# Decoder layer (sparse attention, RWKV-7, MoE): the input projection in plain fp32 instead of three rounded products

## The chip, the cores and the metric

The kernel runs on one core of a Trainium2 chip. The metric is device time in microseconds (us) of one execution. The engines of a core are TensorE (PE; its weight loads are listed apart as PEld), VectorE (DVE), ScalarE (ACT), GpSimd (POOL) and SyncE (SP), which here issues most DMAs. SBUF is the working memory (128 partitions), PSUM the eight accumulator banks of 128 x 512 fp32. TensorE's clock has two levels in what follows, 1.2 and 2.4 GHz, shown as a granted clock of 0.50 and 1.00.

## The reference, cut to what matters

```python
xn = rms_norm(h, norm1_w[l])                    # (512 tokens, 1024)
z = xn @ w_in[l]                                # 1024 x 3496, float32
att_cols, rw_cols = z[..., :D_ATT_COLS], z[..., D_ATT_COLS:]
q, k, v, iq, ik, iw = _split_cols(att_cols, ATT_COL_SIZES)   # 512, 512, 512, 256, 32, 8
q = partial_rotary(rms_norm(q.reshape(...), q_norm_w[l]), positions)
k = partial_rotary(rms_norm(k.reshape(...), k_norm_w[l]), positions)
iq = partial_rotary(iq.reshape(...), positions)
ik = partial_rotary(ik, positions)
att = dsa_sparse_attention(q, k, v, iq, ik, iw)  # each query keeps 128 causal keys by an index score
rw_cols = token_shift(rw_cols, rwkv_mu[l])       # z + mu * (z[t-1] - z[t])
r, kr, vr, wd, ad, gd = _split_cols(rw_cols, RWKV_COL_SIZES) # 3 x 512, 32, 32, 64
rw = rwkv7_time_mix(...)
h = h + jnp.concatenate([att, rw]) @ w_out[l]
h = h + moe_ffn(rms_norm(h, norm2_w[l]), ...)    # top 4 of 32 experts
```

The index score of query t and key s is sum over 8 heads of w[t,h] * relu(iq[t,h] . ik[s]). All arrays are float32; there is one layer.

## The kernel before

The program is a sequence of stages, each a block that all engines leave together: constants, `project`, `attention`, `rwkv` (which also computes the output product), `route`, `experts`. Only `project` and the memory map are touched by the change.

`project` computes z with 512 tokens in 4 tiles of 128 and the 1024 input channels in 8 tiles (k). Before it, x has been scaled to unit norm, token by token. TensorE transposes it into all eight banks (L377); it is then multiplied by norm1_w per channel.

TensorE multiplies here in fp32r, a rounded fp32 form. To keep precision, x and w are both split into a high part (ScalarE's copy to fp32r: `high_part` L462 for w, L468 for x) and a low part (VectorE's difference: `low_part` L568 for w, L575 for x). Each product is three rounds: x_hi w_hi, x_lo w_hi, x_hi w_lo, so 24 matmuls for a group of 8 channel tiles (`group`, L387, L390, L393).

The columns of w_in go through in 15 slices of mostly 256 columns, loaded by SyncE into two ring places (L319); a load waits until the slice two before it has been split. Slices 0 to 7 are token-major: index columns (256 and a tail of 40, which is computed channel-major and turned), Q, K and V (two slices each); a group is one slice and one token tile, with x stationary and w moving. The RWKV columns (7 slices) are channel-major: a group is 128 columns against all 512 tokens, with w stationary. There are 42 groups, and four banks (0 to 3) that they use in turn; `proj_up` counts groups that are done, and ScalarE's `keep` copies them out (`proj_kept`), for Q and K also their squares (L482), for RWKV columns twice, scaled by 1 - mu into `zr` and by mu into `prev`, from which GpSimd's `shift` (L346) adds the previous token.

Between groups, at places written out by hand (`dots_behind`, `IDX_BEHIND`, `Q_BEHIND`), TensorE transposes the rotated index columns, computes the index dot products for token tiles 3, 2, 1 (L412), and transposes the normed Q heads (L427). ScalarE applies relu (L501). VectorE sums the scores over heads (`scores` L642, L644), takes the 128 largest keys in 16 steps of MAX8 and MATCH_REPLACE8 (`take_keys` L654, L655), norms and rotates Q and K (`norm_and_rotate` L624 to L628 and `rotate` L589 to L594). GpSimd sets scores above the diagonal to a large negative number (`causal_scores` L334), and after the keys are taken masks the diagonal once more (`causal_mask` L341). VectorE's order is a list in which the 15 low parts stand between parts of this work. At the end TensorE turns the K heads, and ScalarE and VectorE copy heads of Q and K alternately (L532, L693).

Of the kernel before, what the change touches and what calls it, by code (L numbers as in the profile page):

```python
# [13 lines left out]
ALU = mybir.AluOpType  # L14
# [60 lines left out]
def memory(nc, ctx):  # L75
# [21 lines left out]

    m.win_hi = at("w_in_hi", arena + 112 * K, 2 * KD * 256, F32R)
    m.win_lo = at("w_in_lo", arena, 2 * KD * 256, F32R)
    m.x_hi = at("x_hi", arena + 144 * K, KD * T, F32R)  # L100
    m.x_lo = at("x_lo", arena + 16 * K, KD * T, F32R)
# [141 lines left out]
def project(nc, m, A):  # L243
# [13 lines left out]
    def view(buf, n):  # L257
        w = slices[n][1]
        at = KD * SW * (n % 2)
        return buf[:, at:at + KD * w].rearrange("p (k n) -> p k n", k=KD)  # L260

    x_hi, x_lo = (x[:, :].rearrange("p (k t) -> p k t", k=KD) for x in (m.x_hi, m.x_lo))
# [16 lines left out]
    squares = prev.rearrange("p b t -> p (b t)").rearrange("p (t n) -> p t n", t=NT)  # L279
    m_sem = m.sem  # L280
    par_loaded, pos_loaded, qkw_loaded = m.par_loaded, m.pos_loaded, m.qkw_loaded
    w_loaded = [m_sem(f"w_in_loaded{i}") for i in range(2)]
    hi_ok, lo_ok, par_up, par_ready = m_sem("w_in_hi_ready"), m_sem("w_in_lo_ready"), m_sem("par_up"), m_sem("par_ready")
    xhat_ready, x_up = m.xhat_ready, m_sem("x_transposed")
    xhi_ok, xlo_ok = m_sem("x_hi_ready"), m_sem("x_lo_ready")
# [3 lines left out]
    scored, causal, taken, mask_ok = m_sem("scored"), m_sem("causal"), m_sem("keys_taken"), m_sem("mask_ready")  # L289
# [4 lines left out]
    qkT_act, qkT_dve = m_sem("qkT_by_act"), m_sem("qkT_by_dve")  # L294
# [3 lines left out]
    TAIL = 1  # L298
    groups = [(n, t) for n in range(TOKEN_MAJOR) for t in range(NT if n != TAIL else 1)]
    groups += [(TOKEN_MAJOR + j // 2, j) for j in range(RW_TILES)]  # L300
# [4 lines left out]
    dots_behind = dict(zip((upto[2] - 1, upto[3] - 3, upto[4] - 3, upto[4] - 1, upto[7] - 1, upto[8] - 1), DOTS))  # L305
    IDX_BEHIND, Q_BEHIND = upto[2] - 2, upto[11] - 1
    tailT = m.misc[0:CI - SW, 4128:4640]
    tail_up, tail_kept = m_sem("index_tail_up"), m_sem("index_tail_kept")
# [3 lines left out]
    with nc.Block() as block:  # L312
        @block.sync
        def _(sp):
            for n, (at, w) in enumerate(slices):
                if n >= 2:
                    sp.wait_ge(hi_ok, n - 1)
                    sp.wait_ge(lo_ok, n - 1)
                sp.dma_start(view(m.ring, n), w_dram[:, :, at:at + w]).then_inc(w_loaded[n % 2], 16)  # L319

        @block.gpsimd
        def _(pool):
# [7 lines left out]
            def causal_scores(n):  # L330
                t = DOT_TILES[n]
                pool.wait_ge(scored, n + 1)
                d = score[t][:, t * P:(t + 1) * P]
                nc.gpsimd.affine_select(out=d, in_=d, compare_op=ALU.is_ge, fill=NEG, base=0,  # L334
                                        pattern=[[-1, P]], channel_multiplier=1).then_inc(causal, 1)

            def causal_mask(n):
                t = DOT_TILES[n]
                pool.wait_ge(taken, n + 1)
                d = m.maskb[t][:, t * P:(t + 1) * P]  # L340
                nc.gpsimd.affine_select(out=d, in_=d, compare_op=ALU.is_ge, fill=OFF, base=0,  # L341
                                        pattern=[[-1, P]], channel_multiplier=1).then_inc(mask_ok, 1)

            def shift(j):
                pool.wait_ge(proj_kept, upto[TOKEN_MAJOR - 1] + j + 1)
                nc.gpsimd.tensor_tensor(m.zr[:, j, 1:T], m.zr[:, j, 1:T], prev[:, j % 2, 0:T - 1],  # L346
                                        ALU.add).then_inc(shifted, 1)
# [11 lines left out]
            causal_mask(0)  # L359
            causal_scores(1)  # L360
            for j in range(0, 8):
                shift(j)
            causal_mask(1)
            causal_scores(2)
            for j in range(8, RW_TILES):
                shift(j)
            causal_mask(2)

        @block.tensor
        def _(pe):  # L370
# [9 lines left out]
            def group(g):  # L380
                n, j = groups[g]
                wh, wl = view(m.win_hi, n), view(m.win_lo, n)
                if g >= 4:
                    pe.wait_ge(proj_kept, g - 3)
                if n == TAIL:
                    o = bank[g % 4][0:CI - SW, :]
                    product = lambda x, w, k, **kw: nc.tensor.matmul(o, w[:, k, :], x[:, k, :], **kw)  # L387
                elif n < TOKEN_MAJOR:
                    o = bank[g % 4][:, 0:slices[n][1]]
                    product = lambda x, w, k, **kw: nc.tensor.matmul(o, x[:, k, j * P:(j + 1) * P], w[:, k, :], **kw)  # L390
                else:
                    o, c = bank[g % 4][:, :], slice((j % 2) * P, (j % 2 + 1) * P)
                    product = lambda x, w, k, **kw: nc.tensor.matmul(o, w[:, k, c], x[:, k, :], **kw)  # L393
# [37 lines left out]
            for g in range(len(groups)):  # L431
                group(g)
                if g == upto[1]:
                    pe.wait_ge(proj_kept, upto[1])
                    for t in range(NT):
                        mm = nc.tensor.transpose(bank[4][:, t * (CI - SW):(t + 1) * (CI - SW)],
                                                 tailT[:, t * P:(t + 1) * P], ident[0:CI - SW, 0:CI - SW])
                    mm.then_inc(tail_up, 1)
# [13 lines left out]
        def _(act):  # L452
# [5 lines left out]
            def high_part(n):  # L458
                act.wait_ge(w_loaded[n % 2], 16 * (n // 2 + 1))
                if n >= 2:  # L460
                    act.wait_ge(proj_up, upto[n - 2])
                nc.scalar.activation(view(m.win_hi, n), view(m.ring, n), ACT.Copy).then_inc(hi_ok, 1)  # L462

            high_part(0)
            high_part(1)
            act.wait_ge(x_up, 1)
            for k in range(KD):
                nc.scalar.activation(x_hi[:, k, :], bank[k][:, :], ACT.Copy, scale=m.par[:, k:k + 1]).then_inc(xhi_ok, 1)  # L468

            def keep(g):  # L470
                n, j = groups[g]
                act.wait_ge(proj_up, g + 1)
                if n == TAIL:
                    nc.scalar.activation(tailT, bank[g % 4][0:CI - SW, :], ACT.Copy).then_inc(proj_kept, 1)
                elif n < TOKEN_MAJOR:
                    dst = (idxz, qz, kz, m.v)[n // 2]
                    at, w = SW * (n % 2), slices[n][1]
                    if 2 <= n < 6:
                        i = NT * (n - 2) + j
                        if i >= NT:  # L480
                            act.wait_ge(sq_used, i - NT + 1)
                        nc.scalar.activation(squares[:, j, :], bank[g % 4][:, 0:w], ACT.Square).then_inc(sq_up, 1)  # L482
                    nc.scalar.activation(dst[:, j, at:at + w], bank[g % 4][:, 0:w], ACT.Copy).then_inc(proj_kept, 1)
                else:
                    mu = PAR_AT["rwkv_mu"] + j
                    nc.scalar.activation(m.zr[:, j, :], bank[g % 4][:, :], ACT.Copy, scale=m.ommu[:, j:j + 1])
                    if j >= 2:
                        act.wait_ge(shifted, j - 1)
                    else:
                        act.wait_ge(sq_used, 4 * NT)  # L490
                    nc.scalar.activation(prev[:, j % 2, :], bank[g % 4][:, :], ACT.Copy,
# [18 lines left out]
            for n in range(len(slices)):  # L510
                if 1 <= n < len(slices) - 1:
                    high_part(n + 1)
                for g in range(upto[n - 1] if n else 0, upto[n]):
                    keep(g)
                    if g == upto[1]:
                        act.wait_ge(tail_up, 1)
                        nc.scalar.activation(idxz[:, :, SW:CI], bank[4][:, 0:NT * (CI - SW)].rearrange(
                            "p (t n) -> p t n", t=NT), ACT.Copy).then_inc(tail_kept, 1)
                    if g == IDX_BEHIND:
                        for t in range(NT):  # L520
                            keep_idxT(t)
                    if g in dots_behind:
                        keep_relu(*dots_behind[g])
                if n in (4, 7):
                    a = (n - 4) // 3
                    act.wait_ge(qk_ss, a + 1)
                    nc.scalar.activation(half_ssq(a), half_ssq(a), ACT.Sqrt).then_inc(qk_root, 1)
            act.wait_ge(proj_up, len(groups))
            for i in range(0, 2 * NP, 2):
# [1891 lines left out]
```

## Time and profile before

| what | value |
|---|---|
| time, median of 3 runs | 1633.38 us (1631.7 to 1633.6) |
| time of the profiled execution | 1632.91 us |
| its span | 1631.2 us |
| TensorE busy | 1459.3 us (89%) |
| VectorE busy | 992.1 us (61%) |
| ScalarE busy | 668.4 us (41%) |
| GpSimd busy | 279.6 us (17%) |
| mean granted clock | 0.939 |
| input projection, first product to attention's first | 27.78 to 205.25 us |

Busy time of an engine is the union of its instructions; an instruction that overlaps the next is counted once, so a mean duration can be longer than the distance from start to start. "Idle before" tells how long the engine stood still ahead of an instruction, and the arrow what ended it. A few per cent of the matmul records can be missing.

### The profile page before, as it was taken

What the parts mean: (1) busy time and instruction counts of PE and PEld (TensorE: products, weight loads), DVE (VectorE), ACT (ScalarE), POOL (GpSimd) and SP (SyncE); (2) the same over time, 40 slices, a digit from 0 to 9 for tenths busy, and PEclk for the clock granted to TensorE, in tenths of its full rate; (3) what the DMA queues carried; (4) which work ended last, traced back from release to release, by engine and by line L of the source; (5) the groups of instructions that cost most, each with busy time, mean ns of one, the idle gap of its engine ahead of it and who ended that gap; (6) DMA issues with size and microseconds to landing.
All of it is one profiled execution on the core that took longest, in us unless ns stands there. A gap on an engine that the chain in (4) does not pass through costs nothing. (4 is left out here: it accounts for less than half of the span.)

```text
span 1631.2 us, 26890 instructions
## 1 busy us (share of the span) xinstructions
PE 1459.3 (89%) x10225; PEld 961.5 (59%) x10225; DVE 992.1 (61%) x1314; ACT 668.4 (41%) x733; POOL 279.6 (17%) x242
## 2 busy tenths in 40 slices
PE   4999988788997479999999999999999999999991
PEld 4898853587754355665564664665655655646650
DVE  3589876845342775665664674665656656656744
ACT  4444344221213245454453463462553544534520
POOL 3003303403002021121120220211211201202200
PEclk9999997687998579999999999999999999999995
DMA  4222001000101569999999999999999999999976
GB/s 136 78 78 89 28 1 62 2 4 3 67 1 63 224 233 410 421 421 421 421 413 400 423 413 415 413 411 421 411 401 421 414 402 420 416 407 421 401 327 263
DMA packets 86195, 455.81 MB, mean 279 GB/s; under 512 B 13413, under 2 KB 27806, under 8 KB 36882
## 3 DMA queue, kind: packets, MB, share of 16 engines
q1 hardware_dynamic: 77808, 437.99, 66.4%
q0 software_dynamic: 7392, 16.79, 2.7%
q8 instruction: 49, 0.80, 0.2%
q10 hardware_dynamic: 930, 0.10, 0.0%
q14 instruction: 16, 0.13, 0.0%
HBM read 447.23 MB, written 16.78 MB: 284 GB/s over the span
## 5 line engine op out<-in xcount | busy, mean ns | idle before, releaser
L2258 DVE TENSOR_TENSOR weights_lo<-weights_raw,weights_hi 128x2048 fp32r<-128x2048 f32 x192 | 430.3, 2288 | 145.8 <-ACT weights_hi L2185 144.0
L2185 ACT ACTIVATE weights_hi<-weights_raw 128x2048 fp32r<-128x2048 f32 x192 | 357.9, 1906 | 45.4 <-DMA weights_raw<-in_exp_w_down 31.4
L2085 PE MATMUL bank<-weights_hi,gathered_parts 128*128 128x512 f32 x1024 | 256.8, 393 | 3.0 <-DVE gathered_parts L2265 3.0
L2105 PE MATMUL bank<-weights_raw,gathered_small 128*64 128x512 f32 x1024 | 230.3, 597 | 0.0
L2085 PEld LDWEIGHTS bank<-weights_hi,gathered_parts 128*128 128x128 f32 x1024 | 192.1, 189 | 52.3 <-issue 9.4
L2027 POOL TENSOR_TENSOR small<-small 128x1 f32<-128x1 f32 x48 | 54.8, 1141 | 824.6 <-DVE out_rows L2354 581.4
L2085 PE MATMUL bank<-weights_hi,activation_parts 128*128 128x512 f32 x512 | 137.2, 411 | 21.5 <-ACT weights_hi L2185 21.2
L2105 PEld LDWEIGHTS bank<-weights_raw,gathered_small 128*64 128x64 f32 x1024 | 69.2, 137 | 129.4 <-issue 125.6
L2085 PE MATMUL bank<-weights_lo,gathered_parts 128*128 128x512 f32 x512 | 137.6, 391 | 0.0
L2085 PEld LDWEIGHTS bank<-weights_hi,activation_parts 128*128 128x128 f32 x512 | 93.6, 192 | 54.8 <-ACT weights_hi L2185 30.6
L2105 PE MATMUL bank<-weights_raw,activation_small 128*64 128x512 f32 x512 | 120.4, 602 | 0.0
L2085 PEld LDWEIGHTS bank<-weights_lo,gathered_parts 128*128 128x128 f32 x512 | 96.7, 189 | 20.3
L2197 ACT ACTIVATE bank<-misc 128x512 f32<-128x512 f32 x32 | 19.3, 602 | 169.0 <-DVE misc L2305 169.0
L2085 PE MATMUL bank<-weights_lo,activation_parts 128*128 128x512 f32 x256 | 75.5, 418 | 5.7 <-DVE weights_lo L2258 5.7
L2305 DVE TENSOR_SCALAR misc<-bank 128x512 f32<-128x512 f32 x32 | 22.0, 688 | 87.8 <-PE bank L2125 87.8
L2322 DVE TENSOR_TENSOR activation_parts<-bank,activation_parts 128x512 fp32r<-128x512 f32 x32 | 22.1, 692 | 86.7 <-ACT activation_parts L2201 86.7
L2105 PEld LDWEIGHTS bank<-weights_raw,activation_small 128*64 128x64 f32 x512 | 32.5, 136 | 57.8 <-issue 57.8
L2201 ACT ACTIVATE activation_parts<-bank 128x512 fp32r<-128x512 f32 x32 | 19.1, 597 | 111.4 <-PE bank L2073 111.4
L2085 PEld LDWEIGHTS bank<-weights_lo,activation_parts 128*128 128x128 f32 x256 | 47.2, 195 | 28.5 <-DVE weights_lo L2258 19.9
L390 PE MATMUL bank<-w_in_hi,x_hi 128*128 128x256 f32 x224 | 58.2, 296 | 4.9 <-DVE x_lo L575 4.8
L830 PE MATMUL bank<-w,xt 128*128 128x512 f32 x128 | 58.5, 601 | 0.0
L390 PE MATMUL bank<-w_in_hi,x_lo 128*128 128x256 f32 x224 | 56.3, 288 | 0.0
(455 smaller groups left out, 2089.9 us busy)
## 6 DMA issues: line engine op xcount, KB each, us to landing
weights_raw<-in_exp_w_gu SPq DMA_DIRECT2D x256, 1024.0 KB, 12.5
weights_raw<-in_exp_w_down SPq DMA_DIRECT2D x128, 1024.0 KB, 12.8
ring<-in_w_in SPq DMA_DIRECT2D x13, 1024.0 KB, 5.2
weights_raw<-y_rows SPq DMA_DIRECT2D x16, 512.0 KB, 9.9
w<-in_w_out SPq DMA_DIRECT2D x4, 1024.0 KB, 6.9
h<-in_x SPq DMA_DIRECT2D x4, 512.0 KB, 5.1
xn_rows<-xh SPq DMA_DIRECT2D x4, 512.0 KB, 2.6
out<-h SPq DMA_DIRECT2D x4, 512.0 KB, 5.8
```

The costliest lines, as they stand in the source:

```text
L390: product = lambda x, w, k, **kw: nc.tensor.matmul(o, x[:, k, j * P:(j + 1) * P], w[:, k, :], **kw)
L830: mm = nc.tensor.matmul(out_bank(m, g)[:, :], m.xT[:, k, t * P:(t + 1) * P], m.wo[:, k, half * 512:(half + 1) * 512], start=(k == ks[0]), ...
L2027: G.tensor_tensor(m.nmx[:, 1:2], m.eps[:, 0:1], m.eps[:, 0:1], ALU.add).then_inc(turn, 1)
L2085: mm = MM(o[:, :], stationary, w[:, q, c0 + j * 512:c0 + (j + 1) * 512], start=first, stop=False)
L2105: mm = MM(o[SB * i:SB * (i + 1), :], stationary, w[:, 512 * i:512 * (i + 1)], start=first, stop=False)
L2185: C(w_hi[:, s % 4, :], raw8[:, j, :], ACT.Copy).then_inc(hi_ok, 1)
L2197: C(bank[i][:, :], glu[:, i * 512:(i + 1) * 512], ACT.Sigmoid, scale=ALPHA).then_inc(sigA, 1)
L2201: C(actA[0][:, 4 * i:4 * i + 4, :], bank[6 + i][:, :].rearrange("p (k s) -> p k s", k=4), ACT.Copy).then_inc(actA_hi, 1)
L2258: V.tensor_tensor(w_lo[:, s % 4, :], raw8[:, j, :], w_hi[:, s % 4, :].bitcast(F32), ALU.subtract).then_inc(lo_ok, 1)
L2305: V.tensor_scalar(glu[:, half[i]], bank[i][:, :], LIMIT, None, ALU.min).then_inc(gluA, 1)
L2322: V.tensor_tensor(actA[1][:, 4 * i:4 * i + 4, :], bank[6 + i][:, :].rearrange("p (k s) -> p k s", k=4), actA[0][:, 4 * i:4 * i + 4, :].bit ...
```

## The change

Splitting goes: x is scaled into one fp32 tile (even k by ScalarE, odd by VectorE), w is used as it was loaded, and a group is 8 matmuls on fp32 operands. The slices are one of 296 columns (all index columns, so the tail and its turning go), six of 512 and one of 128, in three places; a load waits until TensorE has finished the slice three before. There are 29 groups: 16 token-major (4 index, 4 each of Q, K, V) and 13 channel-major. `prev` and the squares move to the place of `kT` in `m.w` and get four parts. The second causal masks go: the fill value above the diagonal is now a little over the mark of a taken key, so one comparison serves both. Every engine's order is rewritten: where dots and transposes stand, VectorE's list, GpSimd's shifts around the causal fills, and the copies of Q and K heads, which are all ScalarE's now, Q's right behind group 24, K's after the last shift.

```diff
-    SW = 256
-    slices = [(3 * DH, SW), (3 * DH + SW, CI - SW)]
-    slices += [(at + SW * i, SW) for at in (WQ, WK, WV, ATT_COLS, ATT_COLS + DH, ATT_COLS + 2 * DH) for i in range(2)]
+    slices = [(3 * DH, CI)] + [(at, 512) for at in (WQ, WK, WV, ATT_COLS, ATT_COLS + DH, ATT_COLS + 2 * DH)]
     slices += [(ATT_COLS + 3 * DH, LORA)]
-    TOKEN_MAJOR = 8
+    TOKEN_MAJOR = 4
+    places = [m.ring[:, 0:4096], m.ring[:, 4096:8192], m.w[:, 0:4096]]
...
-    prev = m.misc[:, 2976:4000].rearrange("p (b t) -> p b t", b=2)
+    prev = m.w[:, 6144:8192].rearrange("p (b t) -> p b t", b=4)
...
-    dots_behind = dict(zip((upto[2] - 1, upto[3] - 3, upto[4] - 3, upto[4] - 1, upto[7] - 1, upto[8] - 1), DOTS))
-    IDX_BEHIND, Q_BEHIND = upto[2] - 2, upto[11] - 1
+    dots_behind = dict(zip((5, 6, 9, 10, 21, 22), DOTS))
+    IDX_BEHIND, Q_BEHIND = 4, 24
+    BELOW = -2.9e38
...
-                if n >= 2:
-                    sp.wait_ge(hi_ok, n - 1)
-                    sp.wait_ge(lo_ok, n - 1)
-                sp.dma_start(view(m.ring, n), w_dram[:, :, at:at + w]).then_inc(w_loaded[n % 2], 16)
+                if n >= 3:
+                    sp.wait_ge(proj_up, upto[n - 3])
+                sp.dma_start(view(n), w_dram[:, :, at:at + w]).then_inc(w_loaded[n % 3], 16)
...
             causal_scores(0)
-            causal_mask(0)
+            for j in range(0, 3):
+                shift(j)
             causal_scores(1)
-            for j in range(0, 8):
+            for j in range(3, 9):
                 shift(j)
-            causal_mask(1)
             causal_scores(2)
-            for j in range(8, RW_TILES):
+            for j in range(9, RW_TILES):
                 shift(j)
-            causal_mask(2)
...
-                pe.wait_ge(hi_ok, n + 1)
+                pe.wait_ge(w_loaded[n % 3], 16 * (n // 3 + 1))
                 for k in range(KD):
                     if g == 0:
-                        pe.wait_ge(xlo_ok, k + 1)
-                    product(x_hi, wh, k, start=(k == 0), stop=False)
-                    product(x_lo, wh, k, start=False, stop=False)
-                pe.wait_ge(lo_ok, n + 1)
-                for k in range(KD):
-                    mm = product(x_hi, wl, k, start=False, stop=(k == KD - 1))
+                        pe.wait_ge((x_act, x_dve)[k % 2], k // 2 + 1)
+                    if n < TOKEN_MAJOR:
+                        o, x, y = bank[g % 4][:, 0:slices[n][1]], xn[:, k, j * P:(j + 1) * P], w[:, k, :]
+                    else:
+                        o, x, y = bank[g % 4][:, :], w[:, k, (j % 4) * P:(j % 4 + 1) * P], xn[:, k, :]
+                    mm = nc.tensor.matmul(o, x, y, start=(k == 0), stop=(k == KD - 1))
                 mm.then_inc(proj_up, 1)
...
-            high_part(0)
-            high_part(1)
             act.wait_ge(x_up, 1)
-            for k in range(KD):
-                nc.scalar.activation(x_hi[:, k, :], bank[k][:, :], ACT.Copy, scale=m.par[:, k:k + 1]).then_inc(xhi_ok, 1)
+            for k in range(0, KD, 2):
+                nc.scalar.activation(xn[:, k, :], bank[k][:, :], ACT.Copy, scale=m.par[:, k:k + 1]).then_inc(x_act, 1)
...
+            def root(a):
+                act.wait_ge(qk_ss, a + 1)
+                nc.scalar.activation(half_ssq(a), half_ssq(a), ACT.Sqrt).then_inc(qk_root, 1)
+
+            def keep_heads(a):
+                if a == 1:
+                    act.wait_ge(shifted, RW_TILES)
+                for i in range(NP):
+                    act.wait_ge(qk_up, NP * a + i + 1)
+                    nc.scalar.activation((m.qT, m.kT)[a][:, i, :], bank[4 * (1 - a) + i][:, :], ACT.Copy).then_inc(qkT_act, 1)
+
+            for g in range(len(groups)):
+                keep(g)
+                if g == IDX_BEHIND:
+                    for t in range(NT):
+                        keep_idxT(t)
+                if g in dots_behind:
+                    keep_relu(*dots_behind[g])
+                if g in (upto[2], upto[3]):
+                    root((upto[2], upto[3]).index(g))
+                if g == Q_BEHIND:
+                    keep_heads(0)
+            keep_heads(1)
...
+            dve.wait_ge(x_up, 1)
+            for k in range(1, KD, 2):
+                V.tensor_scalar(xn[:, k, :], bank[k][:, :], m.par[:, k:k + 1], None, ALU.mult).then_inc(x_dve, 1)
...
             ALL = N_SEL // 8
+            scores(0)
+            square_sums(0)
+            take_keys(0, 0, 6)
+            square_sums(1)
+            norm_and_rotate(0, qz)
+            take_keys(0, 6, ALL)
+            scores(1)
+            take_keys(1, 0, ALL)
+            scores(2)
+            norm_and_rotate(1, kz)
+            take_keys(2, 0, ALL)
```

## Rows read from the trace of the kernel before

**Rows 1.** Windows: start and end, length, busy us (instructions) by engine, clock, DMA, GB/s.

```profile
28.00:200.68 172.68, 171.52 (x1088) 149.98 (x1087) 132.02 (x258) 67.87 (x118) 24.56 (x17) 0.98 0.25 77
...
600.00:1631.00 1031.00, 967.38 (x4353) 576.99 (x4351) 616.95 (x548) 459.37 (x386) 172.51 (x109) 0.98 0.98 403
```

**Rows 2.** Groups by line to 215 us, TensorE: busy us, mean ns, idle before.

```profile
L390 PE MATMUL bank<-w_in_lo,x_hi 128*128 128x256 f32 x224 | 32.3, 288 | 0.7 <-DVE w_in_lo L568 0.7
...
L393 PE MATMUL bank<-x_hi,w_in_lo 128*128 128x512 f32 x104 | 25.8, 390 | 0.3 <-DVE w_in_lo L568 0.3
```

**Rows 3.** Order in time, TensorE: start and length in us, instruction.

```profile
97.76 1.12 PE L390 MATMUL bank<-w_in_lo,x_hi 128*128 128x256 f32 x8
...
100.64 0.64 PE L390 MATMUL bank<-w_in_lo,x_hi 128*128 128x256 f32 x4
...
187.78 1.98 PE L393 MATMUL bank<-x_hi,w_in_lo 128*128 128x512 f32 x8
...
193.22 1.07 PE L393 MATMUL bank<-x_hi,w_in_lo 128*128 128x512 f32 x4
```

**Rows 4.** Order in time at the start of the projection.

```profile
17.21 5.79 PE L377 MATMUL bank<-con,xh 128*128 128x128 f32 x32 [0.31 <-DVE small L540]
...
24.51 4.72 ACT L468 ACTIVATE x_hi<-bank,small 128x512 fp32r<-128x512 f32 x8
...
27.78 0.36 PE L390 MATMUL bank<-w_in_hi,x_hi 128*128 128x256 f32 x1 [4.78 <-DVE x_lo L575]
...
37.73 0.28 PE L390 MATMUL bank<-w_in_hi,x_hi 128*128 128x256 f32 x1
```

**Rows 5.** Windows of the clock around the start.

```profile
16.00:18.00 2.00, 1.11 (x5) 0.97 (x6) 1.18 (x6) 1.28 (x1) 1.13 (x5) 1.00 0.23 20
...
29.00:31.00 2.00, 2.00 (x8) 1.52 (x7) 2.00 (x4) 0.23 (x1) 0.00 (x0) 0.50 1.09 380
...
34.80:35.20 0.40, 0.40 (x4) 0.40 (x3) 0.00 (x0) 0.36 (x1) 0.00 (x0) 0.54 0.00 0
```

**Rows 6.** Order in time at the end of the projection.

```profile
200.68 0.69 ACT L486 ACTIVATE w<-bank,small 128x512 f32<-128x512 f32 x1 [4.17 <-PE bank L393]
...
201.83 1.57 ACT L532 ACTIVATE w<-bank 128x512 f32<-128x512 f32 x3
...
202.02 1.28 POOL L346 TENSOR_TENSOR w<-w,misc 128x511 f32<-128x511 f32 x1 [4.15 <-ACT misc L491]
...
204.00 0.69 DVE L693 COPY w<-bank 128x512 f32<-128x512 f32 x1 [0.18 <-PE bank L427]
...
205.25 0.71 PE L724 MATMUL bank<-w 64*128 64x128 f32 x8 [1.29 <-PEq L312]
```

**Rows 7.** The output product: its line, its order in time, its clock.

```profile
L830 PE MATMUL bank<-w,xt x128: 592/592/697, 432.0 to 513.6; 128*128 128x512 f32 x128
...
483.65 7.13 PE L830 MATMUL bank<-w,xt 128*128 128x512 f32 x16
...
490.62 1.04 PE L1251 MATMUL bank<-con,h 128*128 128x128 f32 x8
...
485.00:490.30 5.30, 5.30 (x14) 2.39 (x13) 0.86 (x2) 1.15 (x2) 0.00 (x0) 1.00 0.00 0
```

**Rows 8.** Landings of the two loads issued at 26.7 and 27.1 us.

```profile
DMA to landing us min/median/max: 5.0/6.3/7.5
```

**Rows 9.** VectorE: low parts of w by line; norm and key steps in time.

```profile
L568 DVE TENSOR_TENSOR w_in_lo<-ring,w_in_hi 128x2048 fp32r<-128x2048 f32 x13 | 30.7, 2359 | 28.9 <-ACT w_in_hi L462 28.3 <-DVE w L644 0.3 <-DVE xh L594 0.2
...
97.42 0.35 DVE L624 RECIPROCAL small<-small 128x32 f32<-128x32 f32 x1
...
105.41 0.42 DVE L594 TENSOR_TENSOR xh<-misc 128x256 f32<-128x256 f32 x1
...
182.95 0.43 DVE L654 MAX8 small<-w 128x8 f32<-128x256 f32 x1 [0.18 <-POOL w L334]
...
183.94 0.43 DVE L654 MAX8 small<-w 128x8 f32<-128x256 f32 x1
```

More of the change, by code:

```diff
@@ L288, in project @@
     dot_up, relu_kept, relu_used = m_sem("dots_up"), m_sem("relu_kept"), m_sem("relu_used")
-    scored, causal, taken, mask_ok = m_sem("scored"), m_sem("causal"), m_sem("keys_taken"), m_sem("mask_ready")
+    scored, causal, taken, mask_ok = m_sem("scored"), m_sem("causal"), m_sem("keys_taken"), m_sem("first_mask_ready")
     ang_ready, trig_ready = m_sem("angles_ready"), m_sem("trig_ready")
@@ L293, in project @@
     sq_up, sq_used = m_sem("qk_squared"), m_sem("qk_squares_summed")
-    qkT_act, qkT_dve = m_sem("qkT_by_act"), m_sem("qkT_by_dve")
+    qkT_act = m_sem("qkT_by_act")
     dch, pch = m_sem("dve_step"), m_sem("pool_step")
-    TAIL = 1
-    groups = [(n, t) for n in range(TOKEN_MAJOR) for t in range(NT if n != TAIL else 1)]
-    groups += [(TOKEN_MAJOR + j // 2, j) for j in range(RW_TILES)]
+    groups = [(n, t) for n in range(TOKEN_MAJOR) for t in range(NT)]
+    groups += [(TOKEN_MAJOR + j // 4, j) for j in range(RW_TILES)]
     upto = [sum(1 for g in groups if g[0] <= n) for n in range(len(slices))]
@@ L381, in group @@
                 n, j = groups[g]
-                wh, wl = view(m.win_hi, n), view(m.win_lo, n)
+                w = view(n)
                 if g >= 4:
                     pe.wait_ge(proj_kept, g - 3)
[L385 to L393, printed above, removed]
-                pe.wait_ge(hi_ok, n + 1)
+                pe.wait_ge(w_loaded[n % 3], 16 * (n // 3 + 1))
                 for k in range(KD):
                     if g == 0:
-                        pe.wait_ge(xlo_ok, k + 1)
-                    product(x_hi, wh, k, start=(k == 0), stop=False)
-                    product(x_lo, wh, k, start=False, stop=False)
-                pe.wait_ge(lo_ok, n + 1)
-                for k in range(KD):
-                    mm = product(x_hi, wl, k, start=False, stop=(k == KD - 1))
+                        pe.wait_ge((x_act, x_dve)[k % 2], k // 2 + 1)
[4 more added lines that the diff above has]
+                    mm = nc.tensor.matmul(o, x, y, start=(k == 0), stop=(k == KD - 1))
                 mm.then_inc(proj_up, 1)
@@ L432, in _ @@
                 group(g)
[L433 to L438, printed above, removed]
                 if g == IDX_BEHIND:
@@ L472, in keep @@
                 act.wait_ge(proj_up, g + 1)
-                if n == TAIL:
-                    nc.scalar.activation(tailT, bank[g % 4][0:CI - SW, :], ACT.Copy).then_inc(proj_kept, 1)
+                if n == 0:
+                    nc.scalar.activation(idxz[:, j, :], bank[g % 4][:, 0:CI], ACT.Copy).then_inc(proj_kept, 1)
                 elif n < TOKEN_MAJOR:
[L476 to L479, printed above, removed]
+                    if n < 3:
+                        i = NT * (n - 1) + j
                         if i >= NT:
                             act.wait_ge(sq_used, i - NT + 1)
-                        nc.scalar.activation(squares[:, j, :], bank[g % 4][:, 0:w], ACT.Square).then_inc(sq_up, 1)
-                    nc.scalar.activation(dst[:, j, at:at + w], bank[g % 4][:, 0:w], ACT.Copy).then_inc(proj_kept, 1)
+                        nc.scalar.activation(squares[:, j, :], bank[g % 4][:, :], ACT.Square).then_inc(sq_up, 1)
+                    nc.scalar.activation((qz, kz, m.v)[n - 1][:, j, :], bank[g % 4][:, :], ACT.Copy).then_inc(proj_kept, 1)
                 else:
@@ L486, in keep @@
                     nc.scalar.activation(m.zr[:, j, :], bank[g % 4][:, :], ACT.Copy, scale=m.ommu[:, j:j + 1])
-                    if j >= 2:
-                        act.wait_ge(shifted, j - 1)
-                    else:
-                        act.wait_ge(sq_used, 4 * NT)
-                    nc.scalar.activation(prev[:, j % 2, :], bank[g % 4][:, :], ACT.Copy,
+                    if j >= 4:
+                        act.wait_ge(shifted, j - 3)
+                    else:
+                        act.wait_ge(sq_used, 2 * NT)
+                    nc.scalar.activation(prev[:, j % 4, :], bank[g % 4][:, :], ACT.Copy,
                                          scale=m.par[:, mu:mu + 1]).then_inc(proj_kept, 1)
@@ L508, in keep_idxT @@
                                      ACT.Copy).then_inc(idxT_kept, 1)
[L510 to L529, printed above, removed]
-                act.wait_ge(qk_up, i + 1)
-                dst = (m.qT, m.kT)[i // NP]
-                nc.scalar.activation(dst[:, i % NP, :], bank[(i + NP) % 8][:, :], ACT.Copy).then_inc(qkT_act, 1)
-            act.wait_ge(qkT_act, NP)
+            def root(a):
[19 more added lines that the diff above has]
+            keep_heads(1)
+            act.wait_ge(qkT_act, 2 * NP)
         @block.vector
@@ L597, in _ @@
             dve.wait_ge(proj_kept, upto[0])
-            dve.wait_ge(tail_kept, 1)
             iq = idxz[:, :, 0:NI * DI].rearrange("p t (h d) -> p t h d", h=NI)
```

92 lines of the change are left out of this document (15 added, 77 removed).

## The prediction

> **What bounds the kernel now.** I read the page first (the engines' shares, the slices), then the table by windows, the groups by line, the order in time at both ends of the input projection, and the landings of its loads. The change lies inside one stage. From 28 us to 200.68 TensorE is busy 171.5 of 172.7 us at a granted clock of 0.98, VectorE 132.0, ScalarE 67.9 [rows 1]. What TensorE waits for within it is small: 0.7 us and 0.3 us for a low part [rows 2]. So from its first product at 27.78 us to the end of the last group at about 200.65 (ScalarE takes that bank at 200.68) TensorE sets the end [rows 4, 6]. The stage ends in a barrier, after which attention starts at 205.25; the expert stage from 600 us on moves 403 GB/s at a DMA share of 0.98 [rows 1] and by the code issues its loads only when it is reached, so it has no slack in which a later start could vanish. A microsecond more or less in the projection is one in the span.
>
> **What the product costs now.** The names in the rows give the counts: 672 matmuls of 256 columns (28 groups of 24: three rounds of 8), 24 of 512 for the index tail (by the code), 312 of 512 (13 groups of 24) [rows 2]. Group to group, a 256-column one takes 100.64 - 97.76 = 2.88 us, a 512-column one 193.22 - 187.78 = 5.44 us [rows 3]. Sum: 28 x 2.88 + 14 x 5.44 = 156.8 us. The stretch 27.8 to 200.7 is 172.9 us. The first two groups take 37.73 - 27.78 = 9.95 us instead of 5.76, 4.2 us too much: they are paced by the low parts of x and run at a clock of 0.50 (1.2 GHz) [rows 4, 5]. The other 11.9 us are index transposes, dots, head transposes, the two waits and small gaps.
>
> **What it costs in plain fp32.** The same form is in the trace: the output product, w and xt, 128x128 against 128x512. The code issues 64 of these and the trace records 128, so a plain fp32 matmul runs as two records. Sixteen records in a row, at clock 1.00, take 490.62 - 483.65 = 6.97 us to the start of the next instruction; if the first of them was of the longest sort (0.697), the spacing is (7.13 - 0.697)/15 = 0.429, if of the common one (0.592) 0.436. I take 0.43, and 6.9 us for a group of 16 [rows 7]. A rounded 512-column matmul is 5.44/24 = 0.227 us. So three rounded products cost 0.68 us and the plain one that replaces them 0.86: nearly four units of work in place of three, not one.
>
> - Q, K, V: 12 groups of 8 matmuls, 12 x 6.9 = 82.8 (24 of 2.88 = 69.1 now).
> - RWKV columns: 13 groups, 13 x 6.9 = 89.7 (70.7 now).
> - Index columns: 4 groups of 8 matmuls with 296 columns, 64 records; no row has this width in plain fp32. The cost follows the columns in the rounded form (0.12 at 256, 0.227 at 512), so I scale: 0.43 x 296/512 = 0.25, 16.0 us (11.5 + 5.4 now). From below, a record can hardly be cheaper than a rounded 256-column one (0.12): 7.7 us. From above, a full 0.43: 27.5 us [rows 3, 7]. I take 16.0, since the plain 512-column row differs in width alone.
>
> Sum 188.5 against 156.8: **+31.7 us**.
>
> **The start.** Now the x transposes end at 17.21 + 5.79 = 23.0. ScalarE, held up by the high parts of w, begins x at 24.51, VectorE makes the low parts behind it, and the first product, which waits for one of these, starts at 27.78 [rows 4]. Without both, ScalarE scales x tile 0 at 23.05 (8 tiles take 4.72 us now, 0.59 each; I allow 0.7 for the first), VectorE tile 1 beside it (0.69 us, by its head copy from PSUM of the same size [rows 6]); a tile is then ready each 0.35 us or less, and a pair of 296-column records takes 0.5, so TensorE is not held. It starts at 23.8: **-4.0 us**. The slow opening of two groups goes too: **-4.2 us**, if the clock stays up. It was at 1.00 in the transposes, at 0.50 by 29 us, after the 4.8 us from 23.0 to 27.78 in which TensorE did nothing, and back by about 35.1 (0.54 from 34.8 to 35.2) [rows 4, 5]. With 0.8 us of idleness I take it as staying up. The Trainium skill, "TensorE: Matmul & The Clock Gate", Part 1, says the opposite of the start: the half clock is the default state and only sustained activity lifts it. By that rule the index groups would open at 1.2 GHz. The trace does not agree for this kernel's opening, where the transposes, after 16 us without TensorE, are at 1.00; the fall behind them agrees, and is a rival below.
>
> The first slice must be there. Two loads of 1 MB issued 0.4 us apart took 5.0 and 7.5 us to land, so the queue serves them in order. 1.16 MB issued at 16.53 lands at 22.0 to 22.7, before x is ready; 2 MB more, by the 3 us that the second of the pair added for 1 MB, 6 us later, needed at 40. From then on a slice is reloaded two slices (27.6 us of TensorE) ahead of its use [rows 8]. The loads cost nothing; did the three share the engines evenly, 5.4 MB at 3 us each would put the first at about 33, +9; the 5.0 and 7.5 speak against it.
>
> **Waits and small work that go.** The low-part waits (0.7 + 0.3 [rows 2]) and the turning of the tail (four small transposes, about 0.45 us by my estimate from the groups' spacing): **-1.5 us**. ScalarE loses 14 high parts, VectorE 30.7 us of low parts of w [rows 9]; neither is the bound, so this is worth nothing by itself. The square sums as 8 instead of 16 reductions and the causal masks on GpSimd: nothing, hidden under TensorE; uncovered, each would be under 2 us.
>
> **Order.** What could hold TensorE in the new order? With g the group number, from 0: g 3 ends at 39.8, g 4 at 46.7, g 12 near 107, g 22 near 179, g 24 at 193, and the last at 23.8 + 188.5 + 10.4 = 222.7 (10.4 is the 11.9 above without the 1.5). The index rotation has the 6 us of g 4; it is part of a norm and rotation, which takes 8.3 on a larger tile (97.42 to 105.8); did it take as long, TensorE would wait 2 us. VectorE's work in the stretch without low parts is some 100 us; 28 of it come after g 22 (scores under 4, K norm 8.4, sixteen key steps of 0.99). Were all the rest to come after 107, where ScalarE takes the first root, it would end at 181 and the scores and norm at 193. The last key steps also wait for GpSimd's causal fill, now queued behind shift 8, which waits for the copy of g 24: 193 + 1.3 + 1.3 + 2 (the fill, by the shift's 1.28 and some more) = 198. Then 16 us and the mask: 214 [rows 6, 9]. The margin to the last group is 9 us. ScalarE has two copies of 0.6 to 0.7 in each group of 6.9.
>
> **The end.** From the last bank to attention it is 205.25 - 200.68 = 4.57 now: two copies (1.3), head transposes, and the K copies split over two engines, the last ending at 204.69, 4.0 after the start. Then ScalarE copies all four, and first waits for GpSimd's last shift (starts 1.34 after the last bank is taken, 1.28 long): 2.65 + 4 x 0.52 (1.57/3) = 4.75. **+0.8 us** [rows 6].
>
> **Sum**: 31.7 - 4.0 - 4.2 - 1.5 + 0.8 = +22.8 us. The profiled execution took 1632.9 (span 1631.2 and 1.7 around it), 0.5 under the median of 1633.4. 1632.9 + 22.8 = 1655.7, by the median 1656.2. I say 1656.
>
> **Rivals.**
> 1. *The half clock still meets the opening.* The stretch at 0.50 lasts some 7 us now and loses half of it: +3.5, 1659.5. For: it happened there. Against: the idleness before it shrinks from 4.8 us to 0.8.
> 2. *A feeder becomes late*: the causal fill behind shift 8, or ScalarE's order. It decides once the last key steps end after 222.7, that is if they are over 9 us later than I reckon; each further microsecond is one. Taking 5 beyond it: 1661. For it speaks that VectorE is busy 132 of 173 us now; against it, that it loses 30 of them while the stage grows longer.
> 3. *Faster: a plain matmul costs one record, not two.* The place is the pace of all 25 wide groups. If 128 records were 128 instructions, the product would be 94 us, TensorE would end near 130, and VectorE would become the bound: 100 us of work begun near 32, and some 8 us of handing over, end at 140, and attention starts at about 147 instead of 205: 1575 us. The kernel becomes faster at all once a record takes under 0.43 - 22.8/400 = 0.37 us. The count, 128 records to 64 calls, speaks against.
> 4. *Long plain work lowers the clock.* The rows show 7 us of it at 1.00 [rows 7] and the expert stage, both kinds mixed, at 0.98 over 1000 us [rows 1]. Two points off over 190 us is +4: 1660.
>
> **How the numbers follow.** My forecast, with its own 1652 to 1659: 0.76. Rival 1: 0.09; rival 2: 0.04; rival 3: 0.04; rival 4: 0.03; a wide index slice up to the 0.43 bound (to 1667) 0.03; a cancelling of everything 0.01. The range, 1651 to 1662, takes in rivals 1, 2 and 4, and most of what lies between the bounds of the index groups (1648 to 1667). 0.2% is 3.3 us, about what a measurement tells from no change. Faster 0.04, same 0.01, slower 0.95.
>
> **What would show it.** 25 wide groups of 16 records 0.43 us apart; index groups of 4.0 us; the first product near 23.8 at clock 1.00; TensorE without a gap above 1 us until about 223; VectorE idle before the third scores; attention starting at 228 and every later stage shifted by the same 22 to 23 us. I am wrong if the records are nearer than 0.37 us, or if a stage behind the projection changes its length by more than 2 us.

## The result and the profile after

The changed kernel takes 1654.37 us (median of 4 runs, 1653.45 to 1656.35), the kernel before, timed beside it, 1632.54 us (4 runs, 1631.25 to 1633.6). The ratio is 1.0136, 95% interval 1.0118 to 1.0153: slower by 21.8 us. Forecast were 1656 us and slower by 22.8 us, by a sum over one stage. The profiled execution took 1653.45 us with a span of 1651.7.

The projection again by windows (start and end, length, busy us and instructions of TensorE, its weight loads, VectorE, ScalarE, GpSimd, then clock, DMA share, GB/s), by groups of instructions on TensorE, and in order of time at the start, in the middle and at the end, all of the changed kernel. In order of time, x64 means 64 such instructions merged into one row, and the second number is their length together:

```profile
28.00:221.40 193.40, 193.40 (x526) 89.46 (x524) 99.33 (x229) 42.41 (x83) 16.41 (x15) 1.00 0.16 55
...
L375 PE MATMUL bank<-xt,ring 128*128 128x512 f32 x144 | 62.3, 592 | 0.0
L375 PE MATMUL bank<-ring,xt 128*128 128x512 f32 x128 | 56.0, 594 | 0.0
L375 PE MATMUL bank<-w,xt 128*128 128x512 f32 x64 | 28.2, 595 | 0.0
L375 PE MATMUL bank<-xt,w 128*128 128x512 f32 x64 | 28.2, 595 | 0.0
L375 PE MATMUL bank<-ring,xt 128*128 128x296 f32 x64 | 16.2, 414 | 0.9 <-ACT xt L427 0.9
...
23.36 2.42 ACT L427 ACTIVATE xt<-bank,small 128x512 f32<-128x512 f32 x4 [2.55 <-PE bank L359]
23.36 2.73 DVE L525 TENSOR_SCALAR xt<-bank,small 128x512 f32<-128x512 f32 x4 [2.93 <-PE bank L359]
...
24.19 16.18 PE L375 MATMUL bank<-ring,xt 128*128 128x296 f32 x64 [0.87 <-ACT xt L427]
...
40.22 1.02 PE L375 MATMUL bank<-ring,xt 128*128 128x512 f32 x2
...
101.11 27.63 PE L375 MATMUL bank<-ring,xt 128*128 128x512 f32 x64
128.57 27.63 PE L375 MATMUL bank<-xt,ring 128*128 128x512 f32 x64
...
195.15 0.43 DVE L599 MAX8 small<-w 128x8 f32<-128x256 f32 x1 [3.50 <-POOL w L324]
...
210.88 0.29 DVE L602 TENSOR_SCALAR misc<-w 128x256 f32<-128x256 f32 x1
...
221.47 0.69 ACT L443 ACTIVATE w<-bank,small 128x512 f32<-128x512 f32 x1 [5.60 <-PE bank L375]
...
222.81 1.27 POOL L329 TENSOR_TENSOR w<-w 128x511 f32<-128x511 f32 x1 [5.60 <-ACT w L448]
...
224.12 2.06 ACT L476 ACTIVATE w<-bank 128x512 f32<-128x512 f32 x4 [1.38 <-POOL w L329]
...
226.68 1.02 PE L645 MATMUL bank<-w 64*128 64x128 f32 x8 [1.92 <-PEq L303]
```

The first row carries the result: TensorE works 193.40 of 193.40 us at a clock of 1.00, where it worked 171.52 of 172.68 before, while VectorE fell from 132.0 to 99.3 and ScalarE from 67.9 to 42.4 [rows 1]. Two engines were relieved of a quarter and of more than a third of their work in the stage, and the one that sets its end was given more. The counts say why: 400 records of the wide form (144 + 128 + 64 + 64) for 200 matmuls in the code, two each, and their pace shows where nothing stands between them: the next row behind the 64 records that start at 101.11 starts at 128.57, 27.46/64 = 0.429 us a record, 6.87 us a group. Before, a group of the same columns took 5.44 us or twice 2.88 [rows 3].

| term, us | forecast | measured |
|---|---|---|
| product, against 156.8 before | 188.5 | 16.0 + 25 x 6.865 = 187.6 |
| first product | 23.8 (-4.0) | 24.19 (-3.6) |
| slow opening at half clock | gone (-4.2) | gone; the clock stays at 1.00 |
| rest of TensorE's stretch, against 11.9 | 10.4 | 221.47 - 24.19 - 187.6 = 9.7 |
| last bank taken to attention, against 4.57 | +0.8 | 226.68 - 221.47 = 5.21 (+0.6) |
| attention starts, against 205.25 | 228.0 (+22.8) | 226.68 (+21.4) |
| span | +22.8 | +20.5 |

Of the 21.4 us at the start of attention, 0.9 was made up again behind it. From the start of attention to the first load of the RWKV weights it is 54.7 us before and 55.4 after, the RWKV stage to the loads of the biases 267.7 and 266.6, while no instruction in these stages differs. The mean granted clock over the first of these lengths is 0.94 before and 0.91 after; in the experiments below, which leave these stages alone, the two lengths run from 54.7 to 55.8 and from 266.3 to 268.9. So a microsecond or two of any one trace comes from behind the projection. Where the dips to the half clock fall would fit this; it was not tested apart. The start of attention reads the change more cleanly, to about a microsecond: the first product itself starts at 23.2 to 24.6 in kernels whose code up to there differs little, for a reason given under the opening below.

### The profile page after: what moved, and what is told of

It reads as the page before. It is cut to its first block and busy times, and to the rows that moved or that the text cites. A ratio compares the mean times of both kernels' runs of the same rounds, so it can differ in the third digit from the quotient of the medians.

```text
span 1651.7 us, 25660 instructions
## 1 busy us (share of the span) xinstructions
PE 1485.2 (90%) x9677; PEld 904.4 (55%) x9677; DVE 955.8 (58%) x1283; ACT 639.6 (39%) x696; POOL 271.1 (16%) x239
## 5 line engine op out<-in xcount | busy, mean ns | idle before, releaser
L2006 PE MATMUL bank<-weights_hi,activation_parts 128*128 128x512 f32 x512 | 137.6, 412 | 20.5 <-ACT weights_hi L2106 20.2
L2006 PEld LDWEIGHTS bank<-weights_hi,activation_parts 128*128 128x128 f32 x512 | 93.8, 193 | 53.7 <-ACT weights_hi L2106 28.3
L375 PE MATMUL bank<-ring,xt 128*128 128x512 f32 (+1 forms) x192 | 72.0, 534 | 0.9 <-ACT xt L427 0.9
L2026 PEld LDWEIGHTS bank<-weights_raw,activation_small 128*64 128x64 f32 x512 | 32.5, 136 | 57.9 <-issue 57.9
L375 PE MATMUL bank<-xt,ring 128*128 128x512 f32 x144 | 62.3, 592 | 0.0
```

Of the source, the lines that this page charges most:

```text
L375: mm = nc.tensor.matmul(o, x, y, start=(k == 0), stop=(k == KD - 1))
L2006: mm = MM(o[:, :], stationary, w[:, q, c0 + j * 512:c0 + (j + 1) * 512], start=first, stop=False)
L2026: mm = MM(o[SB * i:SB * (i + 1), :], stationary, w[:, 512 * i:512 * (i + 1)], start=first, stop=False)
```

## The experiments

**The product alone.** The kernel before with its own slices, places, lists and copies, and only this changed: no high and low parts of x and w (x is scaled by two engines, as in the changed kernel), and one plain product; a ring place is free once the groups of its slice are done.

```diff
-                for k in range(KD):
-                    product(x_hi, wh, k, start=(k == 0), stop=False)
-                    product(x_lo, wh, k, start=False, stop=False)
-                pe.wait_ge(lo_ok, n + 1)
-                for k in range(KD):
-                    mm = product(x_hi, wl, k, start=False, stop=(k == KD - 1))
+                pe.wait_ge(w_loaded[n % 2], 16 * (n // 2 + 1))
+                for k in range(KD):
+                    mm = product(xn, w, k, start=(k == 0), stop=(k == KD - 1))
```

> The kernel before with the plain fp32 product and no splitting, but with its own slices of 256 columns and a tail of 40, two places, its own order of all engines. Theory A (TensorE sets the end and a plain record costs about its columns at 2 per 2.4 GHz cycle pair, 0.43 us at 512, 0.22 at 256): index columns 4 groups x 16 x 0.216 + 16 x 0.43 = 20.7 us instead of 16.0 in the changed kernel, Q K V 83 us instead of 82.4, RWKV the same, tail turning back +0.5, end of the stage -0.6: about 5 us slower than the changed kernel, 1659 us, 26 to 27 above the kernel before. Rival B (a part of the loss comes from the new order, the 2 MB slices or the copies on one engine): this kernel lands nearer to the kernel before than the changed one does, under 1650 us.

Measured: 1659.97 us (1655.39 to 1660.97), ratio to the kernel before 1.0157 (1.0136 to 1.0178). Order in time on TensorE, and the first instruction of attention:

```profile
24.61 14.05 PE L385 MATMUL bank<-ring,xt 128*128 128x256 f32 x64 [0.87 <-ACT xt L451]
38.59 7.06 PE L382 MATMUL bank<-xt,ring 128*40 128x512 f32 x16
45.58 3.72 PE L385 MATMUL bank<-ring,xt 128*128 128x256 f32 x16
...
232.57 0.68 PE L684 MATMUL bank<-w 64*128 64x128 f32 x7 [1.29 <-PEq L308]
```

Attention starts 27.3 us later than before and 5.9 later than in the changed kernel (forecast about 27 and 5). The index columns are the visible part: 13.98 us for the four groups and 6.99 for the tail of 40 columns, which costs a full group because all 512 tokens pass by: 21.0 instead of 16.0. So the plain product in the old slices and order, its earlier start and the kept clock counted in, costs 27 us. The changed kernel earns nearly 6 of these back, 5.0 by its one slice of 296 columns and 0.4 by a first product that happens to come earlier (24.19 against 24.61). Rival B is out: on balance nothing in the new order or in the larger loads costs time.

**Half the products.** The changed kernel with the odd channel tiles left out of every group (the output is therefore wrong, and through the router the expert stage differs; it is read at the start of attention).

```diff
-                for k in range(KD):
+                for k in range(0, KD, 2):
...
-                    mm = nc.tensor.matmul(o, x, y, start=(k == 0), stop=(k == KD - 1))
+                    mm = nc.tensor.matmul(o, x, y, start=(k == 0), stop=(k == KD - 2))
```

> The changed kernel with the products of the odd channel tiles left out (4 matmuls a group instead of 8), all else in place. Theory A: TensorE sets the end, so the stage shrinks until VectorE binds; the product falls from 187.6 to 94 us, VectorE's own work of about 100 us with its hand-overs ends near 140, attention starts near 147, the whole at about 1575 us. Rival B (loads or the chain of copies set the pace of the changed kernel): attention starts later than 180 us, the whole over 1608 us.

Measured: 1643.2 us for the whole in a single execution, which says little: the tokens choose other experts, and VectorE makes 204 low parts in the expert stage instead of 192, one more block of 12. From its first load of expert weights to the end of the span this kernel takes 1148.4 us and the changed one 1089.6, 59 more. The stage itself, by windows (same columns), and VectorE, GpSimd and TensorE in order of time:

```profile
24.00:155.36 131.36, 107.45 (x325) 51.16 (x325) 102.42 (x233) 47.99 (x94) 18.43 (x16) 0.92 0.27 93
...
126.60 0.29 POOL L324 TENSOR_SCALAR_AFFINE_SELECT w<-w 128x128 f32<-128x128 f32 x1 [10.77 <-DVEq L593]
126.86 6.27 POOL L329 TENSOR_TENSOR w<-w 128x511 f32<-128x511 f32 x4
126.94 1.74 DVE L573 TENSOR_TENSOR xh<-xh,small 128x512 f32<-128x512 f32 x1
128.71 1.64 DVE L574 TENSOR_TENSOR xh<-xh,misc 128x512 f32<-128x512 f32 x1
...
134.44 0.69 DVE L574 TENSOR_TENSOR xh<-xh,misc 128x512 f32<-128x512 f32 x1
...
154.73 0.29 DVE L603 TENSOR_SCALAR misc<-w 128x256 f32<-128x256 f32 x1
...
155.36 1.01 PE L646 MATMUL bank<-w 64*128 64x128 f32 x6 [12.99 <-PEq L303]
```

Attention starts 71.3 us earlier than in the changed kernel: about 94 us of product taken out (half of 187.6) move the end by 71, and then TensorE stands for 13 us at the end while VectorE's last mask (154.73) releases the stage. That is theory A's change of bound, and TensorE's hold on the end is shown by it; rival B is out, which had attention later than 180. The place of the second bound was forecast 8 us too early (147). VectorE was busy 102.4 us, as reckoned, but idle for 28.9 of the 131.4 instead of the 8 allowed. For some 23 of these it waited for ScalarE (7.4 for a copy of index columns, 6.7 and 1.9 for relu, 4.1 for a root, 2.5 for squares), which mostly follows TensorE's groups, so TensorE still paces part of VectorE's chain. Besides, four shifts, held behind a causal fill, ran in a row beside the K norm, four of whose operations took 1.6 to 1.7 us instead of 0.69. The expectation for the whole (1575) missed by the extra block too.

**A late first product.** The changed kernel, with the first group also waiting for the second slice.

```diff
                 pe.wait_ge(w_loaded[n % 3], 16 * (n // 3 + 1))
+                if g == 0:
+                    pe.wait_ge(w_loaded[1], 16)
```

> The changed kernel, whose first product also waits for the second slice. Theory A (idleness ahead of the first product takes the clock down): the first product starts near 27.5 us instead of 24.2, the granted clock falls to 0.50 for about 7 us behind it, +3.3 for the delay and +3 to 3.5 for the clock: 6 to 7 us slower than the changed kernel, 1661. Rival B (the fall of the clock before came from the gaps between the first rounded products, which waited for low parts): the clock stays at 1.00, +3.3 only, 1657.7.

Measured: 1659.08 us (1658.47 to 1660.55), ratio to the kernel before 1.0159 (1.0143 to 1.0176), 4.7 over the changed kernel's median. Windows around the start (columns as above), and TensorE in order of time:

```profile
23.00:24.50 1.50, 0.14 (x2) 0.00 (x0) 1.32 (x2) 1.32 (x3) 0.00 (x0) 1.00 1.05 388
24.50:25.50 1.00, 0.00 (x0) 0.00 (x0) 1.00 (x3) 1.00 (x2) 0.00 (x0) 0.86 1.05 385
25.50:28.00 2.50, 0.00 (x0) 0.00 (x0) 0.41 (x1) 0.10 (x1) 0.00 (x0) 0.50 1.05 387
28.00:31.00 3.00, 2.96 (x6) 2.19 (x7) 0.00 (x0) 0.00 (x0) 0.00 (x0) 0.50 1.05 388
31.00:32.50 1.50, 1.50 (x5) 1.02 (x4) 0.00 (x0) 0.00 (x0) 0.00 (x0) 0.65 0.85 310
32.50:36.00 3.50, 3.50 (x16) 2.67 (x15) 0.00 (x0) 0.42 (x1) 0.00 (x0) 1.00 0.01 2
...
28.05 22.45 PE L377 MATMUL bank<-ring,xt 128*128 128x296 f32 x74 [4.90 <-DMA ring<-in_w_in]
...
232.51 0.71 PE L647 MATMUL bank<-w 64*128 64x128 f32 x8 [1.92 <-PEq L303]
```

The row of x74 takes in 10 records of the next slice. The kernel before, at its own fall of the clock:

```profile
28.00:28.50 0.50, 0.41 (x3) 0.20 (x2) 0.50 (x2) 0.50 (x2) 0.00 (x0) 0.84 0.73 168
```

With TensorE idle from 23.1 to 28.05 the clock goes to the half level (0.86 in the window 24.5 to 25.5, 0.50 after it), before there is a product at all, and is back at 1.00 after 32.5. Attention starts at 232.51, 5.8 us later than in the changed kernel: 3.9 are the later first product, and 1.9 the half clock, of whose stretch of 6.8 us about 4 fell on products. Theory A holds in kind: idleness alone takes the clock down, without the gaps between rounded products, of which this kernel has none. Its size was too high, 3 to 3.5, since I had placed the whole of the slow stretch behind the first product, where it lies in the kernel before: there 0.84 from 28.0 to 28.5 puts the fall at 28.3, behind the first product at 27.78, and the rise came at 35.2. The Trainium skill ("TensorE: Matmul & The Clock Gate", Part 1) names the half level as the default state and as that after idleness; the fall here, before any product, agrees. In the changed kernel, whose first product comes 0.9 us after the transposes, there is no such stretch.

**Plain index columns, rounded rest.** The kernel before, with the part of the change that its opening needs: one index slice of 296 columns in plain fp32, loaded first into a free place in `m.w`, x scaled into a plain tile by two engines. x is then split from that tile, and Q, K, V and the RWKV columns run as before.

```diff
+                if n == 0:
+                    pe.wait_ge(idx_loaded, 16)
+                    for k in range(KD):
+                        if g == 0:
+                            pe.wait_ge((x_act, x_dve)[k % 2], k // 2 + 1)
+                        mm = nc.tensor.matmul(bank[g % 4][:, 0:CI], xn[:, k, j * P:(j + 1) * P], w_index[:, k, :],
+                                              start=(k == 0), stop=(k == KD - 1))
+                    mm.then_inc(proj_up, 1)
+                    return
...
+                    for k in ((0, 1, 2), (3, 4, 5), (6, 7), ())[j]:
+                        act.wait_ge((x_act, x_dve)[k % 2], k // 2 + 1)
+                        nc.scalar.activation(x_hi[:, k, :], xn[:, k, :], ACT.Copy).then_inc(xhi_ok, 1)
```

> The kernel before with its index columns alone done as in the changed kernel: one slice of 296 columns in plain fp32 with x as scaled, loaded first; x and all other slices still split and multiplied in three rounds of 256 columns. Theory A: index groups 16.0 us instead of 16.96, first product at 24.2 instead of 27.8 (-3.6), the half clock and the waits of the opening gone (-4.2), tail turning gone (-0.5), splitting of x and of the first Q slice hidden beside the index groups: 8 to 10 us faster than the kernel before, 1623 to 1625 us. Rival B (VectorE, whose last mask ends at 200.1 just ahead of TensorE's 200.7 in the kernel before, is as much the bound): it gains at most 3 us.

Measured: 1620.78 us (1619.86 to 1622.16), ratio to the kernel before 0.9927 (0.991 to 0.9943): 11.0 us faster than that one (median 1631.77 in this series), and faster than the changed kernel. TensorE in order of time, and the stretch by windows:

```profile
23.18 16.18 PE L393 MATMUL bank<-w 128*128 128x296 f32 x64 [0.87 <-ACT w L470]
38.98 0.50 PE L400 MATMUL bank<-w_in_hi,x_hi 128*128 128x256 f32 x1
...
28.00:190.00 162.00, 160.97 (x1010) 141.07 (x1008) 132.50 (x258) 67.79 (x118) 24.54 (x17) 1.00 0.23 69
...
194.84 0.72 PE L726 MATMUL bank<-w 64*128 64x128 f32 x8 [1.29 <-PEq L313]
```

The first product starts 4.6 us earlier than before, the index groups run to 38.98 without a break while ScalarE and VectorE split x and the first Q slice beside them, and attention starts at 194.84 instead of 205.25, 10.4 us earlier against the 8 to 10 forecast. Rival B is out: VectorE does the same work (132.5 us against 132.0) in 162 us instead of 173 and is not late, although its last mask ended within 1 us of TensorE's last product in both (189.7 against 190.2 here). The 10.4 us are 4.6 of earlier start, 4.2 of slow opening, 1.0 of index columns (16.0 for 16.97) and about 0.5 of turned tail: what the changed kernel gains at its start, without what it pays behind it. Of the 4.6, 0.7 is an earlier end of the x transposes (22.3 against 23.0), which the change does not make (see the opening below).

**Narrow plain products.** The changed kernel, each product of Q, K and V cut into four of 128 columns.

```diff
+                if 0 < n < TOKEN_MAJOR:
+                    for c in range(4):
+                        for k in range(KD):
+                            mm = nc.tensor.matmul(bank[g % 4][:, c * P:(c + 1) * P], xn[:, k, j * P:(j + 1) * P],
+                                                  w[:, k, c * P:(c + 1) * P], start=(k == 0), stop=(k == KD - 1))
```

> The changed kernel with each product of Q, K and V cut into four of 128 columns (same numbers, 12 groups of 64 records instead of 16, each with its own weight load). Theory A (a record costs its columns and little more, and a weight load is hidden as long as it is shorter than about 0.12 us apart, the pace of the rounded 256-column products): 64 x 0.12 = 7.7 us a group instead of 6.87, +10 us, about 1664. Rival B (a plain weight load of 0.19 us sets the pace of narrow records, and would have bounded a narrow slice in the changed kernel): 64 x 0.19 = 12.2 us a group, +64 us, about 1718. Rival C (neither; 0.11 us each): 7.0, +2 us.

Measured: 1656.23 us in one execution, the kernel before 1630.39 beside it. TensorE in order of time, weight loads by groups:

```profile
56.73 7.41 PE L371 MATMUL bank<-ring,xt 128*128 128x128 f32 x64
64.07 1.14 PE L392 MATMUL bank<-w 32*128 32x512 f32 x8
...
229.78 1.19 PE L652 MATMUL bank<-w 64*128 64x128 f32 x8 [1.92 <-PEq L303]
...
L371 PEld LDWEIGHTS bank<-ring,xt 128*128 128x128 f32 x512 | 57.6, 192 | 1.6 <-issue 1.5
```

A group of 64 records takes 7.34 us up to the next instruction, 0.113 us each ((7.41 - 0.275)/63), close to 2 x 128 columns at 2.4 GHz (0.107). Attention starts at 229.78, 3.1 us later than in the changed kernel, where A had +10, B +64 and C +2: nearest to rival C, and B is out. The weight loads are recorded at 192 ns each and yet pass one per 0.113 us (57.6/512), overlapping one another. Whether they or the columns set the pace at 128 columns is not separated here; at 296 columns a record takes 0.25 us, more than twice that, so they do not set it there.

## Why the prediction was right

Point by point, by its own steps.

- *TensorE sets the end of the stage.* Shown: 193.40 us busy of 193.40; taking half of the product out moved the end by 71 us, to where VectorE's chain released it.
- *A plain matmul is two records of 0.43 us.* Shown: 400 records for 200 matmuls, 0.429 us apart. This step decided the sign. It came from the output product's count of records against the code; its mean duration alone (592 ns against 390 for a rounded one) would have put three rounded matmuls far above one plain one and the change at a large gain.
- *296 columns by scaling, 16.0 us.* Measured 24.19 to 40.22, 4.01 us a group, 0.25 a record. The bounds of 7.7 and 27.5 were wider than needed: with the narrow products three widths are known: 0.113 us a record at 128 columns, 0.25 at 296 and 0.429 at 512.
- *Start, -4.0.* It came out at -3.6: the x transposes ran on to 23.32 instead of 23.0, by the clock (next point). ScalarE's and VectorE's first tiles took what was allowed.
- *Opening, -4.2, with the clock staying up.* Shown both ways, by the changed kernel and by the late start. What was wrong is the reading of the transposes ahead of it. The prediction has them at full clock, since the granted clock is given as 1.00 there, but TensorE's groups from 17.7 to 20.9 us and from 21.6 to 23 in the kernel before show otherwise:

```profile
L377 PE MATMUL bank<-con,xh 128*128 128x128 f32 x17 | 3.8, 421 | 0.0
...
L377 PE MATMUL bank<-con,xh 128*128 128x128 f32 x13 | 1.7, 280 | 0.0
```

  The same form takes 421 ns a record first and about 273 later, and follows at 0.213 us and then at 0.109, twice as fast: the transposes open at the half level and change at 21.5. The first change of the clock that this trace holds is this rise; ahead of it 1.00 stands for no record. The prediction's "The trace does not agree for this kernel's opening" is therefore wrong: the half level does stand at the opening, but it ends among the transposes, ahead of the index groups, and does not reach these. The rise falls at 22.2 in the changed kernel, at 23.0 with the product alone and at 20.1 with plain index columns only, and the first product follows it, at 24.19, 24.61 and 23.18. No edit aimed at that, and why the rise moves is not shown.
- *Rest of the stretch and waits, -1.5.* It was -2.2. The 0.7 more is spread over small gaps; I did not find one place for it.
- *Order.* Margin of the last key steps forecast 9 us, with their end at 213.7 to 214; they ended at 211.2 against a last bank at 221.5, a margin of 10. They waited 3.5 us for the causal fill behind shift 8, as traced through GpSimd's list. A longer wait was not foreseen: 11.95 us, to 152.25, for the causal fill behind shift 2. It cost nothing, as the third scores waited another 4.7 us (to 179.32) for TensorE's dots and ScalarE's relu anyway.
- *End, +0.8.* +0.6, and by the path that was named: last shift from 222.81, ScalarE released by it at 224.12, four copies in 2.06 us.
- *Loads in order of issue.* The first slice was there: the first product waited for x (0.87 us, on ScalarE), not for w. The late start puts the second slice there at 28.05, as forecast (6 us behind the first).
- *Rivals 1, 2 and 4.* None came: the clock stays at 1.00 through all 193.4 us of plain products, and no feeder held TensorE.

The total came close in part by luck: attention was 1.4 us earlier than forecast and the span 2.3 less, while the moment at which the clock rises moves the first product by as much between kernels, and the stages behind were to shift by 22 to 23 us and shifted by 20.5 to 21.4. The term that missed most is the pace of a group, taken at 6.9 instead of 6.865 (0.9 us over 25 groups), then the rest of the stretch (0.7); both errors point the same way and the start by 0.4 the other. Rival 3's size was off too, in a case that did not come: with half the product the stage ended at 155, not 147.

## What to carry to other kernels

Before a rounded multi-round product is replaced by a plain one, count the records of a plain matmul in the trace against the calls in the code, and take the distance from start to start, not the mean duration; here four units of work replaced three on the engine that set the end, and relieving the two others was worth nothing. Such an exchange pays where the splitting stands on the path, which here was only the opening: plain index columns with all else rounded beat both kernels. And where engines are relieved, see first which one the stage ends on.

## What the hardware did that I had not expected

- VectorE's operations on two SBUF operands take 0.69 us for 128 x 512, and 1.63 to 1.74 us while GpSimd's shift, itself a sum of two SBUF tiles, runs beside them (rows of the half products); in that stage a GpSimd shift of 1.27 us becomes 1.57 (6.27/4). In the Trainium skill "SBUF — State Buffer", section "SBUF: two separate sides", the two engines share one pair of ports that one of them holds for a whole instruction. The trace agrees as far as the two go in turn, one VectorE operation (1.64) to one shift (1.57); but such a pair takes about 1.6 us, less than the 1.27 + 0.69 = 1.96 of two whole instructions, so if the lock is what delays them, it does not cover all of their recorded time; which part it covers is not shown.
- A weight load recorded at 0.192 us can follow the last by 0.113 us: loads overlap each other as well as the matmuls.
- A granted clock of 1.00 ahead of the first recorded change need not be one: the x transposes follow at 0.213 us there and at 0.109 behind it.
- The clock fell while TensorE was idle and cost only what was left of the slow stretch when work began: 1.9 us for a stretch of some 7 in the late start.
